# Opening blocks of the differential output product one by one, a fourth with its own weights and bank; another order of the top-k rounds

**Profile.** The page is one execution under the profiler, slowest core; times in us unless marked ns, Lnnn a source line. Parts: engine busy times, 40 slices in busy tenths (PEclk is TensorE's granted clock), DMA queues, the critical chain, the costliest instruction groups (busy, mean ns, idle before and its releaser), DMA issues.

```text
span 1575.8 us, 18857 instructions
## 1 busy us (share of the span) xinstructions
PE 1527.8 (97%) x7498; PEld 1246.3 (79%) x7498; DVE 992.3 (63%) x1592; ACT 661.8 (42%) x1118; POOL 164.9 (10%) x153
## 2 busy tenths in 40 slices
PE   9999999999999999999998999999999999999988
PEld 6777878888888888777766878888888866887776
DVE  7476667866666665778774643434444549988754
ACT  6454434523232234455654532313233445455650
POOL 0000002000000002111101100000001103565100
PEclk9998999999999999999999999999999999999999
DMA  9234345565666542222221243333333222212131
GB/s 372 102 131 128 125 137 169 168 219 187 200 190 198 187 145 85 68 67 59 63 67 55 93 121 99 94 99 95 101 94 96 73 84 67 68 54 68 41 94 54
DMA packets 52458, 181.82 MB, mean 115 GB/s; under 512 B 5793, under 2 KB 6689, under 8 KB 52370
## 3 DMA queue, kind: packets, MB, share of 16 engines
q1 hardware_dynamic: 52370, 180.61, 36.3%
HBM read 177.05 MB, written 3.41 MB: 115 GB/s over the span
## 4 chain that ended last, share of the span: by engine, by line
PE 84%; DVE 7%; ACT 4%; POOL 2%; issue 1%; DMA 1%; SPq 0%; DVEq 0%; ACTq 0%
PE PS L509 22%; PE PS L512 21%; PE PS L510 21%; PE PS L519 2%; PE PS L520 2%; PE PS L522 2%; PE PS L895 1%; PE PS L746 1%; PE PS L565 1%; DVE sb_Wl L1611 1%; PE PS L765 1%; POOL sb_TMD L2256 1%; PE PS L1036 1%; PE PS L1034 1%; PE PS L1035 1%
## 5 line engine op out<-in xcount | busy, mean ns | idle before, releaser
L509 PE MATMUL PS<-sb_Hh,sb_Wh 128*128 128x512 f32 (+1 forms) x1016 | 405.8, 399 | 2.3 <-DVE sb_Hl L1642 2.3
L512 PE MATMUL PS<-sb_Hh,sb_Wl 128*128 128x512 f32 (+1 forms) x1016 | 396.5, 390 | 0.6 <-DVE sb_Wl L1611 0.6
L510 PE MATMUL PS<-sb_Hl,sb_Wh 128*128 128x512 f32 (+1 forms) x1016 | 396.9, 391 | 0.0
L1072 ACT ACTIVATE sb_Wh<-sb_RAW 128x1024 fp32r<-128x1024 f32 x219 | 229.3, 1048 | 297.8 <-PE PS L512 290.6
L1611 DVE TENSOR_TENSOR sb_Wl<-sb_RAW,sb_Wh 128x1024 fp32r<-128x1024 f32 x219 | 274.9, 1256 | 92.1 <-ACT sb_Wh L1072 92.1
L509 PE MATMUL PS<-sb_Oh,sb_Wh 128*128 128x512 f32 x608 | 239.6, 394 | 5.4 <-DVE sb_X L1682 1.8
L512 PE MATMUL PS<-sb_Oh,sb_Wl 128*128 128x512 f32 x608 | 237.9, 391 | 2.7 <-DVE sb_Wl L1611 2.7
L510 PE MATMUL PS<-sb_Ol,sb_Wh 128*128 128x512 f32 x608 | 237.4, 391 | 0.0
L509 PEld LDWEIGHTS PS<-sb_Hh,sb_Wh 128*128 128x128 f32 (+1 forms) x1016 | 190.3, 187 | 59.3 <-issue 15.8
L512 PEld LDWEIGHTS PS<-sb_Hh,sb_Wl 128*128 128x128 f32 (+1 forms) x1016 | 190.2, 187 | 43.1 <-DVE sb_Wl L1611 1.0
L510 PEld LDWEIGHTS PS<-sb_Hl,sb_Wh 128*128 128x128 f32 (+1 forms) x1016 | 190.4, 187 | 39.8 <-issue 1.0
(11 more groups left out here) (368 smaller groups left out, 2045.0 us busy)
## 6 DMA issues: line engine op xcount, KB each, us to landing
sb_RAW<-w SPq DMA_DIRECT2D x128, 512.0 KB, 3.6
sb_ARW<-ada SPq DMA_DIRECT2D x86, 512.0 KB, 4.5
sb_RAW<-diff_in SPq DMA_DIRECT2D x24, 512.0 KB, 3.6
sb_RAW<-gla_in SPq DMA_DIRECT2D x20, 512.0 KB, 3.7
sb_RAW<-in_b SPq DMA_DIRECT2D x16, 512.0 KB, 4.0
sb_RAW<-gla_wo SPq DMA_DIRECT2D x8, 512.0 KB, 3.6
sb_RAW<-diff_wo SPq DMA_DIRECT2D x8, 512.0 KB, 3.6
sb_RAW<-wo SPq DMA_DIRECT2D x8, 512.0 KB, 3.6
```

What stands on the lines that cost most here:

```text
L509: mm(to[0:m, :], WH[si][:, k, 0:m], hi[:, k, :], start=first, stop=False)
L510: mm(to[0:m, :], WH[si][:, k, 0:m], lo[:, k, :], start=False, stop=False)
L512: ins = mm(to[0:m, :], WL[si][:, k, 0:m], hi[:, k, :], start=False, stop=last)
L1072: act(WH[slot_of(b)][:, :, 0:m], RAWS[raw_of(b)][:, 0:8 * m].rearrange("p (k m) -> p k m", k=8), ACT.Copy).then_inc(*done("w_hi", b))
```

**Old kernel.**

- median of 3 runs: 1582.43 us
- the three runs: 1582.61, 1582.43, 1575.84 us
- the profiled execution's own time: 1577.1 us
- its span: 1575.8 us
- granted TensorE clock, mean: 0.991
- PE busy: 1527.8 us (97%)
- DVE busy: 992.3 us (63%)
- ACT busy: 661.8 us (42%)
- POOL busy: 164.9 us (10%)

**Reference program.**

```python
def diff_mixer(h, cos, sin, w_in, lam_vecs, subln_g, w_o, lambda_init):
    q, k, v = jnp.split(h @ w_in, 3, axis=-1)          # 8 heads, two 64-wide halves each; rope on q and k
    ...
    for i in range(T // Q_BLOCK):                      # 4 query blocks of 128, causal
        s = jnp.einsum('bhiqd,bhikd->bhiqk', qb, k[:, :, :, :L])
        p = jax.nn.softmax(jnp.where(mask, s, -jnp.inf), axis=-1)
        a = p[:, :, 0] - lam * p[:, :, 1]
        outs.append(jnp.einsum('bhqk,bhkv->bhqv', a, v[:, :, :L]))
    o = rmsnorm(o, subln_g) * (1.0 - lambda_init)
    return o @ w_o                                     # 1024 x 1024: 8 blocks of 128 output columns

def _dsa_mixer(q, c, iq, ik, iw, w_uk, rel_bias):      # k_sel = min(256, 512 // 4) = 128
    score = jnp.einsum('bqh,bqhs->bqs', iwb * w_scale, jax.nn.relu(dots))
    _, sel = lax.top_k(score, k_sel)                   # for query blocks of 128 rows
    ...                                                # softmax attention over the selected keys
```

**Modification.** It does two things. First, at the end of the differential stage, output block 0 alone opens ahead of head 7's first scores and takes k-steps 0 to 4 there; before, blocks 0 and 1 opened together and took k-steps 0 and 1. Block 1 opens behind those scores. Block 3 gets a weight slot of its own (`W5h`, `W5l`) and PSUM bank 5, takes k-steps 0 to 2 ahead of k-step 7 of blocks 0 to 2, and its other five behind it. ACT and DVE prepare its weights between the pieces of heads 6 and 7. Second, `top_rounds` gives two rounds instead of three to each of the projection blocks n = 10, 11 and 12, and an order by which the last rounds are those of query block 3, the longest: they end behind n = 22 instead of n = 21. The bias table of head 1 is loaded one block later. The shifted slot numbers and the order of `wo_2` in `PLAN` keep the rest as it was.

```diff
 BANKS = {0: 0, 1: 2, 2: 3, 3: 4, 4: 5, 5: 6, 6: 1}
 
 
-THIRD = {MLP0 + 2: 7, DIFF + 2: 7, MLP1 + 2: 8, TWO + 2: 8}
+THIRD = {MLP0 + 2: 7, DIFF + 2: 7, DIFF_WO + 3: 8, MLP1 + 2: 9, TWO + 2: 9}
 
 
 def raw_of(b):
@@ -156,20 +156,22 @@
 
 
 
+
     if b >= TWO_WO + 3:
-        return b - TWO_WO + 6
+        return b - TWO_WO + 7
     return THIRD.get(b, b if b < FIRST else (b - sum(b > n for n in THIRD)) % 3)
 
 
 FOURTH = (MLP0 + 3, DIFF + 3, MLP1 + 3, TWO + 3)
-BANKS[DIFF_WO + 2] = 4
+BANKS.update({DIFF_WO + 2: 4, DIFF_WO + 3: 5})
 BANK = [BANKS.get(b, "turns" if b in THIRD or b in FOURTH else b % 2) for b in range(TWO_WO)]
 SLOT_BEFORE, BANK_BEFORE, NEXT_WEIGHTS = {}, {}, {}
 for _b in range(FIRST, TWO_WO + 3):
     SLOT_BEFORE[_b] = max(n for n in range(_b) if _b in THIRD or slot_of(n) == slot_of(_b))
     if _b < TWO_WO:
         BANK_BEFORE[_b] = max((n for n in range(_b) if BANK[n] == BANK[_b]), default=None)
-    NEXT_WEIGHTS.setdefault(_b - 5 if _b in THIRD else SLOT_BEFORE[_b], []).append(_b)
+    if _b != DIFF_WO + 3:
+        NEXT_WEIGHTS.setdefault(_b - 5 if _b in THIRD else SLOT_BEFORE[_b], []).append(_b)
 
 
 def raw_before(b):
@@ -224,13 +226,14 @@
 
 def top_rounds():
 
+
     left, out = {}, {}
     for n in range(6, 28):
         for i, slot in ((1, 6), (2, 8), (3, 10)):
             if n == slot:
                 left[i] = 16
-        for _ in range(3):
-            i = max(left, key=lambda i: left[i])
+        for _ in range(2 if 10 <= n <= 12 else 3):
+            i = max(left, key=lambda i: left[i] and 16 + left[i] - (6 if i == 3 and left[i] < 13 else 0))
             if left[i]:
                 out.setdefault(n, []).append((i, 16 - left[i]))
                 left[i] -= 1
@@ -289,6 +292,9 @@
         with third_ctx:
             sb("before_third", [P, 26 * 256], c=third_ctx)
             W3h, W3l = (sb(n, [P, 8, 128], R, third_ctx) for n in ("W3h", "W3l"))
+        with ExitStack() as place:
+            sb("before_fourth", [P, 1536], c=place)
+            W5h, W5l = (sb(n, [P, 8, 128], R, place) for n in ("W5h", "W5l"))
         with diff_ctx:
             dvT = sb("dvT", [P, 3, 4, 128], c=diff_ctx)
             RC, RSn = sb("ropec", [P, T], c=diff_ctx), sb("ropes", [P, T], c=diff_ctx)
@@ -299,8 +305,8 @@
             lam2 = sb("lam2", [P, 8], c=diff_ctx)
             posi = sb("posi", [P, T], I32, c=diff_ctx)
         OV = lambda x, n: x[:, 2 * n:2 * n + 2, :].rearrange("p a (c m) -> p (a c) m", m=128)
-        WH = [Wh[:, n] for n in range(3)] + [OV(Oh, n) for n in range(4)] + [W3h[:]]
-        WL = [Wl[:, n] for n in range(3)] + [OV(Ol, n) for n in range(4)] + [W3l[:]]
+        WH = [Wh[:, n] for n in range(3)] + [OV(Oh, n) for n in range(4)] + [W3h[:], W5h[:]]
+        WL = [Wl[:, n] for n in range(3)] + [OV(Ol, n) for n in range(4)] + [W3l[:], W5l[:]]
         CPS = PS[:, 0:2, :].rearrange("p a t -> p (a t)")
         flat = lambda x: x.rearrange("p a t -> p (a t)")
         RAWS = [RAW[:, n, :] for n in range(3)] + [flat(x[:]) for x in (qd, ki, ksT, sct)]
@@ -389,7 +395,7 @@
         where = {"iq": D["in_iq"], "c": D["in_c"], "qa": D["in_q"], "ga": D["in_ag"], "q": D["in_b"], "f": D["in_b"][4:8],
                  "i": D["in_b"][8:12], "gb": D["in_b"][12:16]}
         PLAN += [(D["in_ik"], 72) if n == "ik" else (where[n][j], 128) for n, j in ORDER_2]
-        PLAN += [(D["wo_2"][j], 128) for j in range(8)]
+        PLAN += [(D["wo_2"][slot_of(TWO_WO + j) if j < 3 else j], 128) for j in range(8)]
 
 
 
@@ -470,8 +476,10 @@
                     bias_table(2)
                     bias_table(3)
                 if n == 23:
-                    e.wait_ge(*(at("mask", i) for i in (1, 2, 3)))
+                    e.wait_ge(at("mask", 1), at("mask", 2))
                     bias_table(0)
+                if n == 24:
+                    e.wait_ge(at("mask", 3))
                     bias_table(1)
                 slot(TWO + n)
             for b in range(TWO_WO, TWO_WO + 2):
@@ -811,39 +819,45 @@
                     for b in blocks:
                         add_k(b, k, (Oh, Ol), k == 0, k == 7)
 
-            two, third = (DIFF_WO, DIFF_WO + 1), (DIFF_WO + 2,)
+            first, second, third, fourth = ((DIFF_WO + n,) for n in range(4))
             diff_weigh(6, 3)
             diff_values(7)
-            for b in two:
-                open_block(b)
-            diff_out(two, 0, 1)
+            open_block(DIFF_WO)
+            diff_out(first, 0, 1, 2, 3, 4)
             diff_scores(7, 3)
+            open_block(DIFF_WO + 1)
+            diff_out(second, 0)
             diff_turn(6, 1)
             diff_weigh(6, 0)
-            diff_out(two, 2)
+            diff_out(second, 1)
             diff_weigh(6, 2)
             diff_weigh(6, 1)
-            diff_out(two, 3)
+            diff_out(second, 2, 3)
             diff_scores(7, 2, 0)
+            diff_turn(7, 3)
             diff_rows(6)
-            diff_turn(7, 3)
-            diff_out(two, 4)
+            diff_out(second, 4)
+            diff_out(first, 5)
             diff_scores(7, 1)
             diff_weigh(7, 3)
-            diff_out(two, 5)
+            diff_out(second, 5)
             diff_turn(7, 2, 0)
             open_block(DIFF_WO + 2)
             e.wait_ge(at("d_exp", 7, 1, 1))
             diff_out(third, 0, 1)
+            diff_turn(7, 1)
             diff_weigh(7, 2)
             diff_weigh(7, 0)
-            diff_turn(7, 1)
-            diff_out(third, 2)
             diff_weigh(7, 1)
-            diff_out(third, 3, 4, 5)
+            diff_out(third, 2, 3)
+            diff_out(first + second, 6)
             diff_rows(7)
-            diff_out(two + third, 6, 7)
-            for j in range(3, 7):
+            diff_out(third, 4, 5, 6)
+            open_block(DIFF_WO + 3)
+            diff_out(fourth, 0, 1, 2)
+            diff_out(first + second + third, 7)
+            diff_out(fourth, 3, 4, 5, 6, 7)
+            for j in range(4, 7):
                 project(DIFF_WO + j, (Oh, Ol))
             last_block(DIFF_WO + 7, 3)
 
@@ -1067,6 +1081,8 @@
                     e.wait_ge(at("proj", TWO_WO - 1))
                 elif b == TWO_WO + 3:
                     e.wait_ge(at("r_o", 3))
+                elif b == DIFF_WO + 3:
+                    e.wait_ge(at("d_sc", 7, 1))
                 elif b >= FIRST and b not in THIRD:
                     e.wait_ge(at("proj", SLOT_BEFORE[b]))
                 act(WH[slot_of(b)][:, :, 0:m], RAWS[raw_of(b)][:, 0:8 * m].rearrange("p (k m) -> p k m", k=8),
@@ -1417,6 +1433,7 @@
             diff_copy(7, 2)
             diff_exp(7, 1)
             diff_high(6)
+            w_hi(DIFF_WO + 3)
             diff_copy(7, 1)
             diff_square(7)
             diff_rstd(7)
@@ -1999,6 +2016,7 @@
             diff_scaled(6)
             diff_combine(7, 1)
             diff_low(6)
+            w_lo(DIFF_WO + 3)
             diff_scaled(7)
             diff_low(7)
             e.wait_ge(at("rel"))
```

**Forecast.** TensorE was taken to bound the kernel; 4.1 us of waits, 1.7 us of clock and 1.2 us at the recurrence sum to 7.0 us, 6 to 8 counted. The forecast was 1573 us, range 1567 to 1580 us.

**Outcome.** Faster: a run takes 1.1% less time than it did.

| | before | after |
|---|---|---|
| median | 1579.49 us (4 runs) | 1560.25 us (4 runs) |
| lowest to highest | 1575.84 to 1582.61 us | 1559.27 to 1568.04 us |
| ratio, 95% interval | | 0.9889 [0.9854, 0.9925] |
| the profiled execution's own time | 1577.1 us | 1568.04 us |
| its span | 1575.8 us | 1566.7 us |

The change made the kernel 1.1% faster, about 17.5 us by the ratio (the two medians lie 19.2 us apart). The profiled execution of after happened to be its slowest. It shows 9.1 us less span than that of before, and 10.6 us less idle time on TensorE (1575.8 - 1527.8 = 48.0 before, 1566.7 - 1529.3 = 37.4 after).

The account below looks back on a forecast made before the run.

Parts of the forecast that it names:

- waits in the output product: End of the differential heads: block 3's k-steps and one more ahead of head 7's scores fill TensorE's idle time, about 4.1 us.
- the clock: Output product, 850 to 860 us: the clock reads 0.83 behind two waits; about 1.7 us expected back in most cases.
- the top-k rounds: Third block, TensorE's 3.06 us wait at 1337.84: one round fewer brings DVE's operands 1.5 us earlier; 1.2 us counted.
- block 3's own slot and bank: Output product: three k-steps ahead of k-step 7 (2.1 us) and five behind (3.5 us) cover waits of 1.54 and 1.83 us.
- head 7's first scores: Differential heads: gated by head 7's rope, with 2.74 us idle ahead of them; one more k-step fills 0.7 us.
- POOL's half: Decayed operands in the third block: with DVE's share 1.5 us earlier, POOL's share ends last, so 1.2 us is counted.
- slack for the rounds moved to n = 22: Top-k rounds moved later, to n = 22, should find slack; no size given.
- The strongest way to no gain: Block 3's weights delay head 7's copies, query block 3's mask comes too late for head 0's attention; waits return, 1583 us.

**Why the prediction was wrong.**

The prediction was 1573 us within 1567 to 1580, a gain of 7.0 us: 4.1 from waits in the output product, 1.7 from the clock and 1.2 from the top-k rounds. The kernel came to 1560.25 us, a gain of 17.5 us by the ratio of 0.9889, and 0.9887 when it was measured again. The direction was right, and so was what block 3's own slot and bank do. All three terms were too small, and in the first and the last of them a step of the mechanism was wrong as well.

The main cause of the measured outcome: TensorE was the bound, and it lost long waits at two places. At full clock (span times mean granted clock) the kernel fell from 1564.7 us over 44 runs to 1552.8 us over nine, 11.9 us. With the output product alone changed it fell by 6.9 us, with the top-k rounds and bias loads alone by 6.7. The remaining 5.6 us are less time lost to the lower clock, 13.2 us before and 7.6 after. This split is rough. Over the 44 runs of before the span falls by 1132 us per unit of mean clock, which is less than the whole span. Read along that line, at the same mean clock, the whole change is worth 13.6 us and the two parts 6.8 and 6.3, which add up to 13.1; about 4 us are then the clock's.

- Right: block 3's own slot and bank cover the waits of 1.54 us ahead of k-step 7 and of 1.83 us behind it. Both are gone. With block 0 opened alone but block 3 as before, both stayed (1.54 and 1.85 us).
- Wrong, 0.7 us against 3.0: head 7's first scores were said to be gated by its rope, with one more k-step filling 0.7 of 2.74 us. The idle time from 810 to 820 us was read from a table of stretches and laid to the rope. It was one wait of 2.74 us for block 1's low weights, which DVE made from 814.83 us. Opening block 1 later took it away whole, even without the fourth block (ratio 0.9968).
- Wrong, 1.2 us against 6.7: the operands of the recurrence's levels were to come 1.5 us earlier for one top-k round fewer, and then POOL's half was to end last. POOL's half was not in it: in the profile of before it was done 5.5 us ahead of the levels (at 1332.30 us against 1337.84), and in three kernels the levels started 0.10 us behind the end of DVE's first product.
- Missed in the same term: the change takes a round away ahead of the next set of levels as well, so two rounds of 1.52 us count. That next set had a wait of its own: the profile of before showed one wait of 3.06 us, but two other traces with the same rounds showed two, of 2.3 and 2.9 us. In the profile of before TensorE ran at half clock between the sets, which made its work there 1.8 us longer and hid the second wait: 13.1 us from the start of the first wait to the second set, against 13.3 us with both waits and 8.2 us with the new rounds. And DVE was taken to keep its durations. Its pair of products took 1.6 to 2.1 us beside POOL's products and 0.74 us when it came before them, and with the product and the low weights behind it DVE was done 1.9 us sooner. That accounts for 5.1 of the 6.7 us; where the rest lies is open, and the 6.7 have an error of 0.8. The Trainium skill, "SBUF — State Buffer", section "SBUF: two separate sides", says that VectorE instructions with two SBUF inputs and GpSimd's share a pair of ports, and that whoever starts first holds it for the whole instruction. The traces agree that the two slow each other down: 0.74 us against 1.62 for the same pair on DVE, and on POOL 2.73 us against 1.83 for its own. Which instruction held the ports they don't show.
- The prediction expected slack for the rounds moved to n = 22. They find it, but only with the rest of this part of the change. With two rounds at n = 10 to 12 and the old order and bias loads, the two waits at the levels shrink to one of 0.87 us, but a wait of 3.68 us comes at 1454 us, and the kernel is no faster (0.9996).
- Wrong size, 1.7 us against 4 to 5.6: the clock of 0.83 behind the waits around k-step 7 was expected back. Before has three 10 us stretches at 0.83 to 0.88 behind the four waits (810, 850 and 1340 us), and only one was counted. The cause of the whole term is not settled. Each part alone lost as much to the clock as before (12.6 and 13.8 us), and with four waits filled with idle matmuls the loss was 10.7 ± 1.4 us. For one wait the link holds: from 850 to 860 us the clock read 0.83 in each of the four traces with the 1.83 us wait, and 1.00 in the three traces with the new order of the output product and block 3's own slot, which don't have it, and in the filled one. For the 2.74 us wait it doesn't hold so well. One of three traces with it and without a fill read 1.00 from 810 to 830 us, and one of the whole change, without it, read 0.84 from 820 to 830 us. The losses moved elsewhere in the kernels with one part, and only the whole change kept the gain, in nine runs on two occasions.
- The strongest way to no gain didn't happen. ACT made block 3's weights in idle time, ahead of a copy that still waited 0.50 us. Query block 3's mask, done at 1436.34 us, brought no new wait: the attention's first wait behind it, at 1462.75 us, is the 1.16 us of before.

The Trainium skill, "TensorE: Matmul & The Clock Gate", section "Part 1: The HAM clock gate", says of the cold matmuls at a kernel's start that their number is "run-variable". The runs here show such a spread in the middle of a kernel as well. In two profiles of the kernel after, the clock read 0.83 and 1.00 from 650 to 660 us. 31 runs of the kernel before had mean granted clocks from 0.986 to 0.999, and spans from 1569.7 to 1584.7 us.

**What to carry to other kernels.**

Open every idle stretch in the timeline of the bound engine, and name the wait that ends it, before pricing what fills it: a table of stretches gives its size and not its cause. Where an engine's products stand beside those of an engine that slows them down, moving them can count for more than the work taken away: here two rounds of 1.5 us fewer gave back 5.1 us. When a bracket names the engine that ended a wait for two operands, look at when each of them was done: here the engine named had finished its share 5.5 us before the wait ended. When work is moved later, look at every in-order queue that waits for its end: here a DMA queue that waited for one mask too many held back weights and gave back the whole gain.

**What the runs showed of the hardware.**

- DVE products with two SBUF inputs beside POOL products: a pair of 128x256 took 1.59 to 2.10 us instead of 0.74, a 128x512 took 1.52 instead of 0.69, and a 128x1024 took 2.08 instead of 1.22.
- A low clock doesn't simply add its loss: in the profile of before it filled 1.8 of the 2.9 us of the wait for the next levels' operands (13.1 us over the two sets with one wait and half clock, 13.3 us with two waits and full clock). A single profile can understate what a stretch costs in most runs.
- A wait of 1.8 us was followed by a clock of 0.83 over 10 us in all four traces that had it. The same wait of 2.7 us was followed by 0.84 in one trace, 0.91 in another and 1.00 in a third, and the wait of 2.9 us at the levels by 0.83 in two and 1.00 in one. From 120 to 140 us, in code that the change leaves alone, the clock read 0.87 and 0.62 in the profile of before and 1.00 in one of the two profiles of after. Those two differ by 9 us (1566.7 and 1557.7 us of span), and 7.9 us of that are there by one matmul behind a wait of 1.1 us, which starts at 225.99 us in one and at 218.05 us in the other.
- A filled wait keeps its length: ten, five and six idle matmuls left 0.52, 0.42 and 0.49 us of three waits, and the kernel took the same time.
